# First block of a two-model kernel: the order of weight splits, layer-norm sums, exponentials and output units changed

**Profiler page.** The page is one execution under the profiler, slowest core; times in us unless marked ns, Lnnn a source line. Parts: engine busy times, 40 slices in busy tenths (PEclk is TensorE's granted clock), DMA queues, the critical chain, the costliest instruction groups (busy, mean ns, idle before and its releaser), DMA issues.

```text
span 1938.0 us, 25422 instructions
## 1 busy us (share of the span) xinstructions
PE 1898.1 (98%) x9430; PEld 1553.8 (80%) x9430; DVE 973.7 (50%) x1633; ACT 761.4 (39%) x1306; POOL 765.4 (39%) x325
## 2 busy tenths in 40 slices
PE   7999999999999999999999999999999999999998
PEld 6887688888888788888888888898866688888886
DVE  6655367643354544235444333743688444344444
ACT  6776544322323351233222222423599642222221
POOL 4422043543444234454545444355300135445452
PEclk9999999999999899999999999999999999999999
DMA  5212032332323223973333332234112023323321
GB/s 190 66 44 66 12 108 70 115 104 87 106 87 100 64 83 109 161 193 103 98 98 96 105 102 97 78 100 138 36 34 66 16 83 119 98 87 97 98 90 62
DMA packets 52238, 177.55 MB, mean 92 GB/s; under 512 B 5527, under 2 KB 5911, under 8 KB 52152
## 3 DMA queue, kind: packets, MB, share of 16 engines
q1 hardware_dynamic: 47952, 166.22, 27.0%
q10 hardware_dynamic: 4200, 10.15, 3.5%
HBM read 166.88 MB, written 9.47 MB: 91 GB/s over the span
## 4 chain that ended last, share of the span: by engine, by line
PE 92%; DVE 5%; ACT 2%; issue 1%; POOL 0%; DMA 0%; DVEq 0%; ACTq 0%
PE ps L422 27%; PE ps L424 27%; PE ps L423 27%; PE ps L909 1%; PE ps L895 1%; DVE arena L2237 1%; PE ps L540 1%; DVE arena L2214 1%; PE ps L932 1%; ACT arena L1117 1%; PE ps L605 1%; DVE arena L1635 0%; PE ps L826 0%; PE ps L510 0%; ACT arena L1168 0%
## 5 line engine op out<-in xcount | busy, mean ns | idle before, releaser
L383 POOL TENSOR_TENSOR WL<-raw,WH 128x1024 fp32r<-128x1024 f32 x295 | 735.8, 2509 | 1115.6 <-ACT WH L996 1115.6
L422 PE MATMUL ps<-XH,WH 128*128 128x512 f32 (+1 forms) x1280 | 497.7, 389 | 12.2 <-DVE XL L1586 11.0
L996 ACT ACTIVATE WH<-raw 128x1024 fp32r<-128x1024 f32 x295 | 304.5, 1053 | 509.3 <-PE ps L424 463.4
L423 PE MATMUL ps<-XL,WH 128*128 128x512 f32 (+1 forms) x1280 | 495.8, 387 | 0.0
L424 PE MATMUL ps<-XH,WL 128*128 128x512 f32 (+1 forms) x1280 | 495.6, 387 | 0.0
L422 PE MATMUL ps<-HH,WH 128*128 128x512 f32 x1080 | 424.7, 393 | 0.8 <-DVE HL L1948 0.8
L423 PE MATMUL ps<-HL,WH 128*128 128x512 f32 x1080 | 421.8, 391 | 0.0
L424 PE MATMUL ps<-HH,WL 128*128 128x512 f32 x1080 | 421.7, 390 | 0.0
L422 PEld LDWEIGHTS ps<-XH,WH 128*128 128x128 f32 x1280 | 243.0, 190 | 62.3 <-issue 12.9
L424 PEld LDWEIGHTS ps<-XH,WL 128*128 128x128 f32 x1280 | 242.7, 190 | 48.0
L423 PEld LDWEIGHTS ps<-XL,WH 128*128 128x128 f32 x1280 | 243.0, 190 | 47.5
(11 more groups left out here) (253 smaller groups left out, 1718.3 us busy)
## 6 DMA issues: line engine op xcount, KB each, us to landing
raw<-in_weights SPq DMA_DIRECT2D x301, 512.0 KB, 3.5
tab<-arena ACTq DMA_DIRECT2D x1, 5120.0 KB, 77.3
arena<-tab SPq DMA_DIRECT2D x16, 256.0 KB, 2.9
ftab<-arena ACTq DMA_DIRECT2D x1, 2080.0 KB, 23.5
h<-in_xT SPq DMA_DIRECT2D x8, 256.0 KB, 8.7
out_T<-h SPq DMA_DIRECT2D x8, 256.0 KB, 2.1
arena<-ftab ACTq DMA_DIRECT2D x4, 256.0 KB
arena<-in_pT ACTq DMA_DIRECT2D x1, 512.0 KB, 3.5
```

Of the source, the lines that this page charges most:

```text
L383: nc.gpsimd.tensor_tensor(WL[:, s, :], raw[:, s, :], WH[:, s, :].bitcast(f32), SUB)\
L422: nc.tensor.matmul(out, wh, xh, start=start, stop=False)
L423: nc.tensor.matmul(out, wh, xl, start=False, stop=False)
L996: nc.scalar.activation(WH[:, s, :], raw[:, s, :], ACT.Copy).then_inc(*m["whi"].tick())
```

**Timings so far.**

| what | measured |
|---|---|
| median of 3 runs | 1942.34 us |
| profiled execution, its own time | 1939.8 us |
| its span | 1938.0 us |
| mean granted TensorE clock | 0.987 of full speed |
| TensorE busy (page, part 1) | 1898.1 us, 98% |
| VectorE, ScalarE, GpSimd busy | 973.7, 761.4, 765.4 us |
| fourth input projection starts (timeline of TensorE) | 73.34 us |
| convolution's matmuls, first to last in the chain | 96.17 to 137.42 us |
| of them the last 144 matmuls, without a wait | 16.32 us, from 121.11 us |
| ScalarE's copies of convolution outputs (L1117), one | 0.48 to 0.49 us, four to a group |
| first exponentials (L1168) in the chain | 183.05 us |

**Computes.**

```python
def hybrid_mixer(xn, ...):                       # xn: 512 tokens x 1024
    proj = xn @ w_in                             # 384 + 256 + 32 + 1024 columns
    q_a, kv_a, k_rope, conv_in = jnp.split(proj, [o1, o2, o3], axis=-1)
    q = (rms_norm(q_a, g_q_a) @ w_q_b)           # 8 heads x (64 + 32)
    kv = (rms_norm(kv_a, g_kv_a) @ w_kv_b)       # 8 heads x (64 + 64)
    ...                                          # rope on q_rope and k_rope
    attn = causal_mla_attention(q_nope, q_rope, k_nope, k_rope, v)
    a, gate = jnp.split(conv_in, 2, axis=-1)
    c = a * jax.nn.sigmoid(gate)
    c = causal_depthwise_conv(c, conv_w, conv_b) # width 31, 512 channels
    c = jax.nn.silu(layer_norm(c, conv_ln_g, conv_ln_b))
    return jnp.concatenate([attn, c], axis=-1) @ w_o
```

**Modification.** Five things move. On ScalarE two weight units are split ahead of the wait for the rope table, and TensorE's filling matmuls there go. The copies of the query latents go behind the second convolution group's output, and a split of units behind the tenth. The layer norm's sums over four chunks are first added up by VectorE, so that TensorE sums one chunk in place of four, and its broadcast goes into the value projection. An activation that loads the table of the exponential stands ahead of attention; the exponentials of the first pair of heads go ahead of the split of the convolution's result, whose scores take the PSUM banks in the other order, with a wait for two banks each in place of all four. Last, the first output unit goes ahead of the values of the third pair (and the same in the second model's attention), and the copy of the values' result out of PSUM ahead of the second transposes' copies.

```diff
@@ TensorE
-            def ln_columns(x, ready):
-                for c in range(4):
-                    ready(c)
-                    for t in range(TT):
-                        last = nc.tensor.matmul(ps[:, 7, t:t + 1], x[:, c, t * P:(t + 1) * P], ones[:, 0:1],
-                                                start=c == 0 and t == 0, stop=c == 3, skip_group_check=True)
+            def ln_columns(x):
+                pe.wait_ge(*m["ln_add"].next(3))
+                for t in range(TT):
+                    last = nc.tensor.matmul(ps[:, 7, t:t + 1], x[:, t * P:(t + 1) * P], ones[:, 0:1],
+                                            start=t == 0, stop=True, skip_group_check=True)
...
+                else:
+                    pe.wait_ge(*m["tile_free"].upto(2 * c - 2))
...
             for j in range(5):
-                if j == 3:
-                    keep_busy(14, 5)
                 project(2, 4, 2, XH, XL)
...
                 if g == 2:
+                    pe.wait_ge(*m["qkv_g"].next(3))
                     total(1)
...
-            ln_columns(lnsq, lambda c: pe.wait_ge(sems["ln_sq"], c + 1)).then_inc(*m["norm_sum"].tick())
-            project(1, 2, 4, HH[:, 3:5, :], HL[:, 3:5, :], m["qkv_lo"], hooks={4: spread})
+            project(1, 2, 4, HH[:, 3:5, :], HL[:, 3:5, :], m["qkv_lo"],
+                    hooks={6: lambda: ln_columns(lnsq[:, 0, :]).then_inc(*m["norm_sum"].tick())})
             m["qkv_lo"].next(2)
-            by_token(1, 2, S, HH[:, 3:5, :], HL[:, 3:5, :])
-            pe.wait_ge(*m["tile_free"].upto())
+            by_token(1, 2, S, HH[:, 3:5, :], HL[:, 3:5, :], hooks={0: spread})
...
+                if n == NP1:
+                    pe.wait_ge(sems["l1_done"], 8 * NP1)
+                    w_o((0, 1), m["cv_lo"])
                 if n >= 2:
                     mla_values(n - 2)
                 if n < NP1:
                     mla_scores(n, 2)
-                if n == NP1:
-                    pe.wait_ge(sems["l1_done"], 8 * NP1)
-                    w_o((0, 1), m["cv_lo"])
@@ ScalarE
             phases(1, (2, 3))
+            upper(b.u + 6)
             act.wait_ge(*m["ang_r2"].next())
...
-            for c in range(3):
-                act.wait_ge(*m["qkv_g"].next())
-                nc.scalar.activation(HH[:, c, :], qkv[:, c, :], ACT.Copy).then_inc(*m["qkv_hi"].tick())
...
-            upper(b.u + 4)
             for g in range(GPE):
                 conv_out(g)
+                if g == 1:
+                    for c in range(3):
+                        act.wait_ge(*m["qkv_g"].next())
+                        nc.scalar.activation(HH[:, c, :], qkv[:, c, :], ACT.Copy).then_inc(*m["qkv_hi"].tick())
...
+                if g == 9:
+                    upper(b.u + 4)
...
-            act.wait_ge(sems["used"], b.u + 1)
-            for c in range(4):
-                act.wait_ge(sems["ln_act"], c + 1)
-                nc.scalar.activation(WOH[c], cacc[:, c, :], ACT.Copy).then_inc(sems["cv_hi"], 1)
+            nc.scalar.activation(small[:, 95:96], small[:, 0:1], ACT.Exp).then_inc(sems["warm"], 1)
             close(1, 4)
-            upper(b.u + 4)
+            def conv_split():
+                act.wait_ge(sems["used"], b.u)
+                for c in range(4):
+                    act.wait_ge(sems["ln_act"], c + 1)
+                    nc.scalar.activation(WOH[c], cacc[:, c, :], ACT.Copy).then_inc(sems["cv_hi"], 1)
+                upper(b.u + 4)
...
                     mla_exp(n, 0, 3, 7)
                     mla_exp(n, 1, 3, 8)
+                    if n == 0:
+                        conv_split()
+                if n >= 2:
+                    mla_evict(n - 2)
@@ VectorE
+            def ln_add(out, x, y, sem, count):
+                dve.wait_ge(sem, count)
+                dve.wait_ge(*m["ln_add"].upto())
+                V.tensor_tensor(out, x, y, ADD).then_inc(*m["ln_add"].tick())
...
+                if g == 12:
+                    ln_add(acc[:, :], cacc[:, 0, :], cacc[:, 1, :], sems["ce_done"], 8 * PH)
+            for c in (2, 3):
+                ln_add(acc[:, :], acc[:, :], cacc[:, c, :], sems["ce_done"], 4 * PH * (c + 1))
...
+                if j == 3:
+                    for c in range(1, 4):
+                        ln_add(lnsq[:, 0, :], lnsq[:, 0, :], lnsq[:, c, :], sems["ln_sq"], c + 1)
```

More of the change, by code:

```diff
@@ L54 @@
 kr_rope krr_hi krr_lo qr_part qr_sum q_hi q_lo q1_hi q1_lo k1_hi taps u_ok tz_used ce_done s1_done l1_done e1_done i1_done
-n1_done t1_done p1_g0 p1_rest v1_done v1_out at_hi at_lo ln_sum ln_mu ln_bc ln_xc ln_sq ln_xn ln_act cv_hi cv_lo warm y_out y_tmp e_g ffn_t ffn_g ffn_gelu ffn_u hid_s hid_hi
+n1_done t1_done p1_g0 p1_rest v1_done v1_out at_hi at_lo ln_add ln_sum ln_mu ln_bc ln_xc ln_sq ln_xn ln_act cv_hi cv_lo warm y_out y_tmp e_g ffn_t ffn_g ffn_gelu ffn_u hid_s hid_hi
 hid_lo r_ok v_ok y_ok cu_t tab_done tab_out tab_st bc_in col_ok kv_ok kr_ok kr_pad kr_hi kr_lo silu_ok
@@ L455, in project, with by_token @@
                     m["tile_free"].n += nt
-            def by_token(nu, nk, n, xh, xl):
+            def by_token(nu, nk, n, xh, xl, hooks={}):
                 for j in range(nu):
@@ L474, in by_token @@
                             last.then_inc(*m["tile_done"].tick())
+                        if t in hooks:
+                            hooks[t]()
                 b.u += nu
@@ L570, in mla_scores @@
                         for r in range(2):
-                            nc.tensor.matmul(ps[:, 2 * (c % 2) + r, at:at + w], low[HALF[r], n, q],
+                            nc.tensor.matmul(ps[:, 2 * ((c + 1) % 2) + r, at:at + w], low[HALF[r], n, q],
                                              of[HALF[r], KN[n], 0:w], start=k == 0, stop=False)
@@ L575, in mla_scores @@
                             i = 32 * (2 * (n % 2) + r)
-                            last = nc.tensor.matmul(ps[:, 2 * (c % 2) + r, at:at + w], low[i:i + 32, 4 + n // 2, q],
+                            last = nc.tensor.matmul(ps[:, 2 * ((c + 1) % 2) + r, at:at + w], low[i:i + 32, 4 + n // 2, q],
                                                     of[i:i + 32, KRR, 0:w], start=False, stop=k == 2)
@@ L636, in _ @@
                 if g == 2:
+                    pe.wait_ge(*m["qkv_g"].next(3))
                     total(1)
-            def convolved(c):
-                pe.wait_ge(sems["ce_done"], 4 * PH * (c + 1))
             project(1, 3, 2, HH, HL, m["qkv_lo"])
             m["qkv_lo"].next(3)
-            ln_columns(cacc, convolved).then_inc(sems["ln_sum"], 1)
+            ln_columns(acc).then_inc(sems["ln_sum"], 1)
             project(1, 3, 2, HH, HL, hooks={3: ln_mean})
@@ L946, in _ @@
                     pair_scores(n, 1)
+                if n == NP:
+                    pe.wait_ge(sems["l2_done"], 8 * NP)
+                    w_o2((0, 1))
                 if n >= 2:
@@ L953, in _ @@
                     keep_busy(6, 6)
-                if n == NP:
-                    pe.wait_ge(sems["l2_done"], 8 * NP)
-                    w_o2((0, 1))
                 if 1 <= n <= NP:
@@ L1086, in _ @@
             phases(2, (0, 1))
-            upper(b.u + 4)
+            upper(b.u + 5)
             phases(2, (2, 3))
@@ L1092, in _ @@
             close(2, 2)
-            upper(b.u + 3)
+            upper(b.u + 4)
             phases(3, (0, 1))
-            upper(b.u + 4)
             phases(3, (2, 3))
@@ L1146, in _ @@
             upper(b.u + 4)
-            root(CC)
             for t in range(4):
@@ L1150, in _ @@
                 nc.scalar.activation(HH[:, KN[t], :], ps[:, (b.t + t) % 4, :], ACT.Copy).then_inc(sems["k1_hi"], 1)
+                if t == 2:
+                    root(CC)
             close(1, 4)
@@ L1177, in mla_copy, with mla_evict, mla_out @@
                       .then_inc(sems["p1_rest" if g else "p1_g0"], 1)
-            def mla_out(n):
+            def mla_evict(n):
+                if n >= 2:
+                    act.wait_ge(sems["at_lo"], n - 1)
                 act.wait_ge(sems["v1_done"], n + 1)
                 nc.scalar.activation(O1[:, n % 2, :], ps[:, 6, :], ACT.Copy).then_inc(sems["v1_out"], 1)
+            def mla_out(n):
                 act.wait_ge(sems["v1_out"], n + 1)
@@ L1197, in _ @@
                 if n >= 2:
-                    if n >= 4:
-                        act.wait_ge(sems["at_lo"], n - 3)
                     mla_out(n - 2)
@@ L1719, in _ @@
             invert(False)
+            add_square(1)
             root_ = inverse(False)
@@ L1722, in _ @@
                 normalised(c, "g_q_a", c, root_)
-            add_square(1)
             for g in range(4, 7):
@@ L1763, in _ @@
                 close(1, 2)
-            invert(False)
             for t in range(4):
+                if t == 3:
+                    invert(False)
                 dve.wait_ge(*landed(1, 4, t))
@@ L1773, in _ @@
                 V.tensor_tensor(cacc[:, c, :], cacc[:, c, :], root_, MUL).then_inc(sems["ln_xn"], 1)
-            for t in range(4):
```

(9 more changed lines are left out.)

**Estimate beforehand.** The prediction took TensorE to bound the kernel almost everywhere; its terms, 4.5 + 4 + 6 + 3.5 + 3 - 1 = 20 us saved, gave 1922 us, with a range of 1913 to 1933.

**Effect.** The edit hardly moved the run time (-0.32%).

Over 18 runs each the changed kernel took 1933.05 us (1930.32 to 1936.29) against 1939.09 us before; the ratio of the two is 0.9968, with a 95% interval of 0.9958 to 0.9979. That is a gain of 6 us, where 20 us were forecast. One of the runs of before, at 3470.65 us, lies far above the other 17 (1933.68 to 1946.03); it is not part of the ratio, and without it the median of before is 1938.72 us. The forecast had started from the median of three runs, 1942.34 us, so the kernel before is itself about 3 us faster than the forecast took it to be.

A forecast was written before the change was run, and what follows sets the result against it.

The forecast's parts named there:

- Units ahead, no filling matmuls: Before the rope table: splitting the fourth projection's units earlier removes 3.3 us of filling matmuls and a 1.2 us GpSimd wait: 4.5 us.
- The convolution's outputs: In the convolution: the 4.0 us wait for its first output goes; unit splits may cost up to 2 us; net 4 us.
- Sums by VectorE: Layer norm: 32 one-column matmuls become 8 per sum, saving about 6 us, plus 3.5 us from avoiding the lower clock.
- The first transposes gain nothing, or lose 1 us: Start of attention: convolution split and two units precede the second head pair's exponentials, so earlier exponentials bring 0 to -1 us.
- the strongest way to the other side: Attention: new order starves TensorE, the clock drops, some 50 matmuls at 0.43 us plus waits eat all gains; 1953 us.
- The output unit ahead of the values: In attention: running an output unit before the values covers a 2.5 us wait and its slow restart: 3 us.

**Why the prediction was wrong.**

The gain was forecast as 20 us and measured as 6 us. The main cause is the part that puts the first pair's exponentials ahead of the convolution's split: it was priced at a loss of at most 1 us, and it cost about 6 us. With that part alone undone the kernel took 1927.24 us instead of 1933.05, and the point at which attention's results enter the output projection came 7.7 us sooner. With it the whole change was worth no more than its first step, the units ahead: that step alone gave 1933.26 us.

The rest of the shortfall lies in two more steps, told below with the lead, which is how much sooner TensorE reaches the same instruction than it did before. By the traces the block gained a lead of 2.1 us where 20 were forecast. The time itself, 1933.05 us, lies closer to the forecast's 1922 than the gain does, by luck: the kernel before was about 3 us faster than the three runs from which the forecast started.

- **Units ahead, no filling matmuls: 4.5 us forecast.** At the end of the input projections the trace shows a lead of 4.6 us. That is right at this point, but the next one shows that it was not kept.
- **The convolution's outputs: 4 us more forecast.** The lead after the convolution is 4.5 us, no more than ahead of it. The step that failed is the addition of these two terms. The kernel before with the units part alone had a lead of 4.2 us at the end of the projections and of 0.4 us after the convolution. VectorE and ScalarE set the pace there, and they had got later: the units split ahead put GpSimd beside VectorE's work on the rope table, six operations of which took 7.94 us instead of 4.32, and TensorE then waited 2.1 us for the norm's factor. (That the one led to the other is read off the traces; no run tests it alone.) The reordering in the convolution by itself brought 4.1 us, as forecast, but that only restored the lead. A wait for VectorE ahead of the next sum also grew, from 0.8 to 1.3 us. Together the two terms gave 4.5 us, not 8.5.
- **Sums by VectorE: 6 us for the columns and 3.5 us for the clock.** At the first sum the lead rose from 4.5 to 8.2 us, about what was forecast for it. But a part of this is not the sum's: with the units ahead alone and all 32 columns still there, no slow matmul followed either, and the lead rose by 1.5 us. The forecast's premise, that 32 such columns bring the lower clock behind them, did not hold each time. The second sum gained nothing. Its 32 columns had covered waiting time, and the adds that replaced them stood on VectorE ahead of the work that frees the PSUM banks, and beside GpSimd: three adds took 3.55 us, and the subtraction behind them 2.84 instead of 0.69. TensorE stood still for 4.5 us and still ran slow matmuls of 0.43 us afterwards. With this sum back on TensorE attention began 2.4 us sooner. The failed step is that VectorE's adds would lie beside TensorE's projections and cost nothing. Both sums and the dropped bank wait together gave 2.5 us of the 9.5.
- **The first transposes gain nothing, or lose 1 us.** The lead fell from 7.0 to -2.2 us here, a loss of 9.2 us. This is the failed step that cost most. The forecast saw that the split and its two units would delay ScalarE's copy. It missed that the same units would put GpSimd beside VectorE's normalising, which grew from 1.27 to 5.17 us, and that the 4.5 us stop would bring the clock to 0.54 for the next 14 us. With GpSimd held back until VectorE had normalised, the normalising took 1.27 us again, but the stop was still 3.3 us; with only ScalarE's copy of the first transposes moved ahead it was 4.5 us; with both it was 0.6 us and the clock stayed at 1.00. The forecast had named this, a stopped TensorE whose clock drops in attention, as the strongest way to the other side. It took place, but smaller: the forecast had it eat all gains and end at 1953 us, and it ate 9.2.
- **The output unit ahead of the values: 3 us forecast.** The wait of 2.5 us is gone and so is the slow restart; the lead rose by 4.3 us.

The terms that the traces show are 4.5, 2.5, -9.2 and 4.3, which add up to the 2.1 us of lead at the output projection. A wait of 1.3 us in the second attention is gone too, and the two traces differ by 3.5 us in all. How the medians come to 6.0 us is not settled in full: the trace of the changed kernel is that of its slowest run, and its 18 runs, of the same program, lie between 1930.3 and 1936.3 us, all those under 1931 at a mean granted clock of 0.989 and all others at 0.987.

The Trainium skill's page "SBUF — State Buffer", section "Who interferes with whom", says that a VectorE instruction with two SBUF inputs, or a tensor_scalar or copy in its two-port mode, shares a port pair with a GpSimd instruction that reads SBUF, and that whichever comes first keeps it for its whole length. This case's traces agree: in the changed kernel, of the four normalisings that began 0.4 us after GpSimd's the longest took 2448 ns, against at most 1.27 us for all four together without GpSimd, while a logit operation of 128x512, which reads one input from PSUM, took 0.69 us both with GpSimd at work (before, at 183.88 us, GpSimd from 180.86 to 185.58) and without (after, at 176.88 us).

**What to carry to other kernels.**

When a split of weights moves on one engine, look at where its second half lands on the next: here it came to lie beside VectorE's work three times, and twice beside what TensorE was about to wait for. Leads of one engine may be added only where the engines that feed it get earlier too. And a run of tiny matmuls that waits for its inputs one by one may be hiding a wait; it can't be priced by its length. A wait that is taken away must be looked for again one stage on.

**What the runs showed of the hardware that was not expected.**

VectorE's 1.27 us became 5.17 us beside two GpSimd operations of 4.67 us together, and GpSimd's pair grew to 5.54 us beside VectorE's adds and subtractions. Six VectorE operations for the rope table took 7.94 us beside six of GpSimd, and 4.32 without.

A stop of 4.5 us was followed by the lower clock over some 12 us of attention, where the clock had been 0.98 from 171 to 187 us. With a stop of 1.3 us the clock stayed at 1.00. After the one of 3.3 us it was 0.63 from 187 to 201 us. After 32 one-column matmuls the clock fell in the kernel before, at 144.96 us, and did not with the units ahead alone, at 144.51 us.

The rest of the program, from the sum at 298.70 us before (296.61 after) to the end, took 1639.3 us in the trace of before and 1634.4 us in that of the kernel with the units part alone, with the same instructions. In the other traces it was between 1634.6 and 1638.0 us, with the second attention's reordering in all of them. The difference of 5 us between the first two lies in the granted clock. It is seen in two stretches, counted from that sum: over the 80 us from 320 us on, and over the 40 us from 1080 us on, where it is 0.91 before and 0.96 with the units part alone. The first stretch, before and then with the part alone:

```profile
618.70:698.70 80.00, 79.88 (x338) 62.51 (x337) 44.87 (x69) 35.09 (x50) 34.01 (x14) 0.91 0.27 83
616.85:696.85 80.00, 79.88 (x352) 63.86 (x351) 44.87 (x69) 36.40 (x52) 34.51 (x15) 0.96 0.29 92
```

A clock that is 0.05 higher over 120 us is worth an estimated 6 us, about what is missing. Why it was higher there isn't shown. A difference of some 5 us between two traces can thus arise behind the code that was changed, and only the stages, or many runs, tell a gain of this size.
